# One weight unit in six of the expert stage: its low part from GpSimd instead of VectorE

**Profiler page.** The page is one execution under the profiler, slowest core; times in us unless marked ns, Lnnn a source line. Parts: engine busy times, 40 slices in busy tenths (PEclk is TensorE's granted clock), DMA queues, the critical chain, the costliest instruction groups (busy, mean ns, idle before and its releaser), DMA issues.

```text
span 1540.0 us, 20357 instructions
## 1 busy us (share of the span) xinstructions
PE 1497.4 (97%) x7614; PEld 1272.8 (83%) x7614; DVE 1175.3 (76%) x836; ACT 956.2 (62%) x733; POOL 32.0 (2%) x47
## 2 busy tenths in 40 slices
PE   7999999999999899999999999999999999999996
PEld 7987789999798688888888888888888888888885
DVE  4456554444656688898888889889889889888887
ACT  4334444344444477777767777777777777776774
POOL 1001200000000200000000000000000000000000
PEclk9999999999999899999999999999999999999998
DMA  9654555555453559999999999999999999998992
GB/s 331 212 168 156 200 189 171 187 190 190 158 200 110 206 209 364 383 321 378 379 323 373 370 335 363 376 339 352 376 365 332 362 380 322 376 380 323 373 369 102
DMA packets 207801, 446.27 MB, mean 290 GB/s; under 512 B 7040, under 2 KB 45952, under 8 KB 207760
## 3 DMA queue, kind: packets, MB, share of 16 engines
q1 hardware_dynamic: 205936, 439.38, 79.1%
q0 software_dynamic: 1824, 6.33, 1.2%
HBM read 444.63 MB, written 1.05 MB: 289 GB/s over the span
## 4 chain that ended last, share of the span: by engine, by line
PE 90%; DVE 6%; issue 2%; ACT 1%; DMA 1%; DVEq 0%; POOL 0%; SPq 0%; POOLq 0%; ACTq 0%
PE ps L1225 28%; PE ps L1227 28%; PE ps L1226 28%; DVE wlo L328 3%; PE ps L1601 1%; DMA raw<-in_ret_w_in 1%; PE ps L1567 1%; PE ps L1568 1%; DVE h L846 0%; ACT whi L321 0%; PE ps L1559 0%; DVE centred L837 0%; DVE h L829 0%; DVE xg L1105 0%; PE ps L1246 0%
## 5 line engine op out<-in xcount | busy, mean ns | idle before, releaser
L328 DVE TENSOR_TENSOR wlo<-raw,whi 128x2048 fp32r<-128x2048 f32 x413 | 942.2, 2292 | 266.3 <-ACT whi L321 266.2
L321 ACT ACTIVATE whi<-raw 128x2048 fp32r<-128x2048 f32 x414 | 793.2, 1918 | 343.6 <-PE ps L1227 338.1
L1225 PE MATMUL ps<-whi,xg_hi 128*128 128x512 f32 x896 | 354.4, 396 | 0.2 <-DVE xg_lo L803 0.2
L1227 PE MATMUL ps<-whi,xg_lo 128*128 128x512 f32 x896 | 349.8, 390 | 0.0
L1226 PE MATMUL ps<-wlo,xg_hi 128*128 128x512 f32 x896 | 349.2, 390 | 0.0
L1227 PEld LDWEIGHTS ps<-whi,xg_lo 128*128 128x128 f32 x896 | 168.3, 188 | 35.7
L1226 PEld LDWEIGHTS ps<-wlo,xg_hi 128*128 128x128 f32 x896 | 168.5, 188 | 33.5
L1225 PEld LDWEIGHTS ps<-whi,xg_hi 128*128 128x128 f32 x896 | 168.4, 188 | 33.4 <-issue 0.3
L1225 PE MATMUL ps<-whi,gT_hi 128*128 128x512 f32 x448 | 175.3, 391 | 0.0
L1227 PE MATMUL ps<-whi,gT_lo 128*128 128x512 f32 x448 | 174.6, 390 | 0.0
L1226 PE MATMUL ps<-wlo,gT_hi 128*128 128x512 f32 x448 | 174.4, 389 | 0.0
(11 more groups left out here) (186 smaller groups left out, 1231.5 us busy)
## 6 DMA issues: line engine op xcount, KB each, us to landing
raw<-in_moe_w_in SPq DMA_DIRECT2D x221, 1024.0 KB, 5.9
raw<-in_moe_w_out SPq DMA_DIRECT2D x112, 1024.0 KB, 5.3
raw<-in_ret_w_in SPq DMA_DIRECT2D x24, 1024.0 KB, 6.1
raw<-in_ffn_w_in SPq DMA_DIRECT2D x22, 1024.0 KB, 5.0
raw<-in_ffn_w_out SPq DMA_DIRECT2D x11, 1024.0 KB, 4.8
raw<-in_ret_w_out SPq DMA_DIRECT2D x8, 1024.0 KB, 4.7
raw<-in_kv_w SPq DMA_DIRECT2D x8, 1024.0 KB, 5.2
raw<-in_moba_w_q SPq DMA_DIRECT2D x4, 1024.0 KB, 5.3
```

Source lines behind the costliest of these rows:

```text
L321: nc.scalar.activation(whi[:, u % SPLIT, :], src, ACT.Copy).then_inc(hi_done, 1)
L328: nc.vector.tensor_tensor(wlo[:, u % SPLIT, :], src, whi[:, u % SPLIT, :].bitcast(F32), ALU.subtract).then_inc(lo_done, 1)
L1225: pe.matmul(dst, a_hi, b_hi, start=start, stop=False, skip_group_check=True)
L1227: return pe.matmul(dst, a_lo, b_hi, start=False, stop=stop, skip_group_check=True)
```

**Old kernel.**

- time, median of 3: 1542.62 us (1540.09 to 1546.54)
- span of the profiled execution: 1540.0 us
- PE busy: 1497.4 us (97%)
- DVE busy: 1175.3 us (76%)
- ACT busy: 956.2 us (62%)
- POOL busy: 32.0 us (2%)
- low parts on VectorE (L328), 413: 942.2 us, 2292 ns each
- high parts on ScalarE (L321), 414: 793.2 us, 1918 ns each
- chain that ended last, by engine: PE 90%, DVE 6%, issue 2%, ACT 1%, DMA 1%

**Computes.**

```python
def swiglu(x, w_in, w_out):
    gate, up = jnp.split(x @ w_in, 2, axis=-1)
    return (jax.nn.silu(gate) * up) @ w_out

def moe_swiglu(x, router, w_in, w_out):
    ...
    for e in range(N_EXPERTS):            # 8; hidden width 3584
        out = out + gates[:, e:e + 1].astype(x.dtype) * swiglu(xt, w_in[e], w_out[e])
```

**Patch.** In the first pass, unit 3 of every block of 6 (counted from the stage's first unit; 56 units in all) gets its low part from GpSimd (`pool_split_lo`), which counts it in a semaphore of its own, `pool_lo_done`. VectorE skips the unit and adds 2 to `lo_done` with the unit after it. TensorE waits for `pool_lo_done` ahead of such a unit, and SyncE waits for both ahead of the load that reuses its `raw` slot.

```diff
+    POOL_PART = 3
...
-        def load_unit(sp, u, r, src, rows, back=RAW):
+        def load_unit(sp, u, r, src, rows, back=RAW, pool_round=None):
             if u >= RAW or not isinstance(r, int):
                 sp.wait_ge(lo_done, number(u - back + 1, r))
+            if pool_round is not None:
+                sp.wait_ge(pool_lo_done, pool_round)
...
-        def write_lo(dve, u, r, src):
+        def write_lo(dve, u, r, src, units=1):
             dve.wait_ge(hi_done, number(u + 1, r))
             nc.vector.tensor_tensor(wlo[:, u % SPLIT, :], src,
-                                    whi[:, u % SPLIT, :].bitcast(F32), ALU.subtract).then_inc(lo_done, 1)
+                                    whi[:, u % SPLIT, :].bitcast(F32), ALU.subtract).then_inc(lo_done, units)
...
+            def pool_split_lo(u, r, src):
+                pool.wait_ge(hi_done, number(u + 1, r))
+                pool.tensor_tensor(wlo[:, u % SPLIT, :], src, whi[:, u % SPLIT, :].bitcast(F32),
+                                   ALU.subtract).then_inc(pool_lo_done, 1)
+
+            pool_split_lo(U_MOE + POOL_PART, 0, kept[:, POOL_PART - FIRST_KEPT, :])
+            with pool.Fori(1, NEB * EX) as r:
+                pool_split_lo(U_MOE + POOL_PART, r, raw[:, (U_MOE + POOL_PART) % RAW, :])
...
-            def job(j, first=False, last=False):
+            def job(j, pooled, first=False, last=False):
                 def split(i, b=0):
+                    if pooled and i == POOL_PART:
+                        return
+                    units = 2 if pooled and i == POOL_PART + 1 else 1
...
-            def unit_ready(u, r=0):
-                pe.wait_ge(lo_done, number(u + 1, r))
+            def unit_ready(u, r=0, pooled=False):
+                if pooled and (u - U_MOE) % 6 == POOL_PART:
+                    pe.wait_ge(pool_lo_done, (u - U_MOE) // 6 + 1 + r)
+                else:
+                    pe.wait_ge(lo_done, number(u + 1, r))
```

More of the change, by code:

```diff
@@ L206, in build @@
         lo_done = sem("lo_done")
+        pool_lo_done = sem("pool_lo_done")
         unit_used = sem("unit_used")
@@ L321, in write_hi, with split_lo @@
             nc.scalar.activation(whi[:, u % SPLIT, :], src, ACT.Copy).then_inc(hi_done, 1)
-        def split_lo(dve, u, r=0):
-            write_lo(dve, u, r, raw[:, u % RAW, :])
-        def write_lo(dve, u, r, src):
+        def split_lo(dve, u, r=0, units=1):
+            write_lo(dve, u, r, raw[:, u % RAW, :], units)
+        def write_lo(dve, u, r, src, units=1):
             dve.wait_ge(hi_done, number(u + 1, r))
             nc.vector.tensor_tensor(wlo[:, u % SPLIT, :], src,
-                                    whi[:, u % SPLIT, :].bitcast(F32), ALU.subtract).then_inc(lo_done, 1)
+                                    whi[:, u % SPLIT, :].bitcast(F32), ALU.subtract).then_inc(lo_done, units)
         def moe_source(i, e, b):
@@ L401, in kept_loads, with job_loads, pool_split @@
                                  ).then_inc(kept_landed, 16)
-            def job_loads(e, j, first=False, last=False):
+            def job_loads(e, j, pooled, first=False, last=False):
+                def pool_split(i, n):
+                    return n if pooled and i % 6 == POOL_PART else None
                 def block_loads(b, parts, back=RAW):
                     for i in parts:
-                        load_unit(sp, U_MOE + i - 6, NEB * j + b, *moe_source(i, e, b), back)
+                        n = NEB * j + b
+                        load_unit(sp, U_MOE + i - 6, n, *moe_source(i, e, b), back,
+                                  pool_split(i, n + i // 6 - 1) if back == RAW else None)
                 if first:
@@ L414, in job_loads @@
                 else:
-                    load_unit(sp, U_MOE + 3, NEB * j, *moe_source(3, e, 0))
+                    load_unit(sp, U_MOE + 3, NEB * j, *moe_source(3, e, 0), RAW, pool_split(3, NEB * j))
                 with sp.Fori(3 if first else 1, NEB) as b:
@@ L423, in pass_loads @@
             def pass_loads(first):
+                if first:
+                    sp.wait_ge(pool_lo_done, NEB * EX)
                 first_loads(0, U_MOE, NEB * first)
@@ L426, in pass_loads @@
                     kept_loads()
-                job_loads(0, first, first=True)
+                job_loads(0, first, first == 0, first=True)
                 with sp.Fori(1, EX - 1) as e:
-                    job_loads(e, e + first)
-                job_loads(EX - 1, EX - 1 + first, last=True)
+                    job_loads(e, e + first, first == 0)
+                job_loads(EX - 1, EX - 1 + first, first == 0, last=True)
             pass_loads(0)
@@ L1147, in add_scattered @@
                                                op0=ALU.mult, op1=ALU.add, accum_out=row_sums).then_inc(summed, 1)
-            def job(j, first=False, last=False):
+            def job(j, pooled, first=False, last=False):
                 def split(i, b=0):
+                    if pooled and i == POOL_PART:
+                        return
+                    units = 2 if pooled and i == POOL_PART + 1 else 1
                     if first and isinstance(b, int) and 0 <= 6 * b + i - FIRST_KEPT < KEPT:
-                        write_lo(dve, U_MOE + i, NEB * j + b, kept[:, 6 * b + i - FIRST_KEPT, :])
+                        write_lo(dve, U_MOE + i, NEB * j + b, kept[:, 6 * b + i - FIRST_KEPT, :], units)
                     else:
-                        split_lo(dve, U_MOE + i, NEB * j + b)
+                        split_lo(dve, U_MOE + i, NEB * j + b, units)
                 def block(b, splits):
@@ L1194, in jobs_from @@
             def jobs_from(start):
-                job(start, first=True)
+                pooled = start == 0
+                job(start, pooled, first=True)
                 with dve.Fori(start + 1, start + EX - 1) as j:
-                    job(j)
-                job(start + EX - 1, last=True)
+                    job(j, pooled)
+                job(start + EX - 1, pooled, last=True)
             jobs_from(0)
@@ L1570, in scatter, with moe_in_product @@
                 last.then_inc(scattered, 1)
-            def moe_in_product(u, r, part, first_of=None):
+            def moe_in_product(u, r, part, pooled, first_of=None):
                 for q in range(2):
@@ L1576, in moe_in_product @@
                         pe.wait_ge(xg_lo_done, 2 * first_of + q + 1)
-                    unit_ready(u + q, r)
+                    unit_ready(u + q, r, pooled)
                     for c in range(4):
@@ L1583, in moe_in_product, with moe_out_product @@
                     last.then_inc(unit_used, 1)
-            def moe_out_product(u, r, first, last_k, parts=(0, 1), buf=0):
+            def moe_out_product(u, r, first, last_k, pooled, parts=(0, 1), buf=0):
                 for q in parts:
-                    unit_ready(u + q, r)
+                    unit_ready(u + q, r, pooled)
                     for c in range(2):
@@ L1602, in transposes_g, with moe_block, job @@
                 last.then_inc(gT_done, 1)
-            def moe_block(j, b, first, parts=(0, 1)):
+            def moe_block(j, b, first, pooled, parts=(0, 1)):
                 n = NEB * j + b
                 pe.wait_ge(e_silu, n)
-                moe_in_product(U_MOE - 2, n, 0)
+                moe_in_product(U_MOE - 2, n, 0, pooled)
                 transposes_g(n - 1)
-                moe_in_product(U_MOE, n, 1)
+                moe_in_product(U_MOE, n, 1, pooled)
                 pe.wait_ge(gT_lo_done, n)
-                moe_out_product(U_MOE + 2, n, first, False, parts)
-            def job(j, last_job=False):
-                moe_in_product(U_MOE, NEB * j, 0, first_of=j)
+                moe_out_product(U_MOE + 2, n, first, False, pooled, parts)
+            def job(j, pooled, last_job=False):
+                moe_in_product(U_MOE, NEB * j, 0, pooled, first_of=j)
                 pe.wait_ge(y_lo_done, 2 * j + 2)
@@ L1617, in job @@
                 scatter(j, 0)
-                moe_in_product(U_MOE + 2, NEB * j, 1)
+                moe_in_product(U_MOE + 2, NEB * j, 1, pooled)
                 pe.wait_ge(summed, T * j + 1)
@@ L1623, in job @@
                 last.then_inc(selT_done, 1)
-                moe_block(j, 1, True)
+                moe_block(j, 1, True, pooled)
                 with pe.Fori(2, NEB - 1) as b:
-                    moe_block(j, b, False)
+                    moe_block(j, b, False, pooled)
                 n = NEB * j + NEB - 1
-                moe_block(j, NEB - 1, False, (0,))
+                moe_block(j, NEB - 1, False, pooled, (0,))
                 transposes_g(n)
@@ L1633, in job @@
                     gather(j + 1)
-                moe_out_product(U_MOE + 2, n, False, False, (1,))
+                moe_out_product(U_MOE + 2, n, False, False, pooled, (1,))
                 if not last_job:
@@ L1637, in job @@
                 pe.wait_ge(gT_lo_done, n + 1)
-                moe_out_product(U_MOE + JOB_UNITS - 2, NEB * j, False, True, buf=1)
```

(6 more changed lines are left out.)

**Outcome.** The kernel now needs 5.2% more time.

The changed kernel takes 1621.47 us (median of 4, 1620.37 to 1622.20) against 1541.36 us before (median of 4 in the same comparison): 1.0516 times as long, 95% interval 1.0500 to 1.0532. The spans of the two profiled executions differ by as much, 1618.5 and 1540.0 us.

A forecast was written before the change was run, and what follows sets the result against it. TensorE was taken as the bound, busy 199.02 of 200 us. 72 us inside the blocks and 6 us for opening units made 78 us, plus 3 us for VectorE held up; predicted 1624 us, from 1600 to 1650.

The forecast's parts named there:

- VectorE's hold: Expert stage: GpSimd's subtraction delays VectorE's next low part by about 2 us, mostly covered by TensorE's lateness; 3 us added.
- Moving work off VectorE gains nothing: Expert stage: taking work off VectorE gains next to nothing, as its 2.29 us per unit fits inside TensorE's 2.72 us.
- GpSimd's price: GpSimd's low part of a unit takes 4.54 us, against 2.29 us on VectorE.
- The way out that had been named: GpSimd alone needs under 3 us, fits the window, about 1541 us; chance of within 0.5% was 0.03.
- the first term: Units inside the blocks: 48 begin some 1.5 us late each, 72 us.
- the other two: 8 units that open an expert lose perhaps 0.7 us each, 6 us; VectorE being held up adds 3 us.
- VectorE's margin: VectorE's next low part ends about 2 us later; TensorE is late by nearly as much, and VectorE's margin takes the rest.
- The later reload: Reloading the unit's slot later costs nothing, as it has several units of lead.

**Why the prediction was right about the time, and where its terms were off.**

**What sets the time.** The main cause of the 80 us is that TensorE waits for GpSimd's low part. In the changed kernel's list of who waited for whom it does so 49 times:

```profile
PEld ps L1253 <- POOL wlo L526: 76.7, 49, 1.7
PE ps L1253 <- POOL wlo L526: 56.2, 49, 1.2
```

Columns are who waited for whom, total us, times, longest us. The first row is the load ahead of the unit's first matmul: it puts a 128x128 block of tokens into TensorE, and the unit's columns then move past it, 512 at a time (the tokens are not the moving operand). The reason is the one that was forecast: with three slots, TensorE has two units of other work, 5.44 us, between setting a slot free and needing it filled. ScalarE's 1.92 us and about 0.5 us of hand-overs and of a slower first matmul leave 3.0 us for the low part. VectorE's 2.29 us fit, GpSimd's 4.60 us do not: 1.57 us lost in a block. This was tested from both sides: with GpSimd doing half of the columns (2.40 us) and every wait kept, the kernel took 1542.28 us; with that half followed by small operations that nothing uses, up to 4.7 us, so that TensorE waited as long but VectorE's low parts kept their 2.29 us, it took 1617.45 us. What the wait does not explain is VectorE's hold at the job ends, 6 us (below).

**Moving work off VectorE gains nothing: right.** With GpSimd doing half of its unit's columns and the other half left out, VectorE's busy time in the profile was 1062.5 us instead of 1175.3, and the time was the same (ratio 0.9995, 0.9985 to 1.0005).

**GpSimd's price: right.** The forecast took 4.54 us from the single such operation in the old kernel; the 55 of the new one took 4.64 us on average, and 4.59 to 4.60 us in the middle of a job. The way out that had been named, that GpSimd alone needs under 3 us, is thereby gone; half of the columns took 2.40 us and ended before VectorE's next low part began. Of the 0.1 to 0.3 us that had been allowed for TensorE to start behind it, 0.06 us showed, and about 0.1 us in a slower first matmul. The Trainium skill, in "GPSIMD Engine Reference", section 3.1, has 4497 ns on GpSimd and 2293 ns on VectorE for an elementwise addition of two operands at 2048 floats; the trace agrees, with 4.54 us and 2.29 us for a subtraction.

**The sum: three terms off, which partly cancel.** The forecast had 48 units at 1.5 us, 8 that open a job at 0.7 us, and 3 us for VectorE: 81 us. The nearness of 81 to the measured 80 us is in part luck: the first term was some 8 us too large, the other two together some 5 us too small.

- It counted too many units. In a job's last block TensorE does the transposes and the gather of the next expert's tokens just ahead of this unit, and in the trace it doesn't wait for GpSimd there. Five blocks of each job pay, 40 x 1.57 = 63 us. Only the last job, which gathers nothing, pays in its last block too, 1 us.
- An opening unit pays 1.0 us, not 0.7: the interval from its high part to that of the next block's unit rises from 18.8 to 19.8 us. 8 x 1.0 = 8 us. About 0.3 us of it comes from a hold the other way round: GpSimd begins here while VectorE's low part still has 0.44 us to go, and takes 4.91 us instead of 4.60.
- VectorE's hold costs nothing inside a job, as forecast, but it does at a job's end. There the held low part delays VectorE's copy of the next expert's gathered tokens, and TensorE waits 1.35 us for it instead of 0.49 us: 7 x 0.86 = 6 us, twice the 3 us allowed. With VectorE not held and the wait kept, TensorE's wait at this place was 0.40 us.

```profile
1069.15 0.66 PE L1591 MATMUL ps<-ident,xg 128*128 128x128 f32 x4 [1.35 <-DVE xg L1128]
...
1078.23 2.29 DVE L333 TENSOR_TENSOR wlo<-raw,whi 128x2048 fp32r<-128x2048 f32 x1 [0.20 <-ACT whi L325]
...
1080.08 4.91 POOL L526 TENSOR_TENSOR wlo<-raw,whi 128x2048 fp32r<-128x2048 f32 x1 [16.53 <-ACT whi L325]
...
1085.05 0.50 PE L1253 MATMUL ps<-whi,xg_hi 128*128 128x512 f32 x1 [0.71 <-POOL wlo L526]
```

These rows of the changed kernel's timeline are the end of one job and the opening unit of the next. Before, the first of them had this:

```profile
1029.66 0.66 PE L1559 MATMUL ps<-ident,xg 128*128 128x128 f32 x4 [0.49 <-DVE xg L1105]
```

Together 63 + 1 + 8 + 6 = 78 us, of the 78.5 us by which the profiled spans differ.

**VectorE's margin: the conclusion held, its reason was thin.** The forecast said that TensorE's lateness would cover the held-up low part. Inside a job it does (in one block ready at 1047.34, needed at 1048.10). But the two delays are close: the same GpSimd work with no matmul waiting for it still took 1590.42 us, because VectorE's next low part took 4.04 us instead of 2.29. When GpSimd's work was broken up so that VectorE wasn't held, and still no matmul waited for it, the kernel took 1542.77 us. The wait alone cost 74 us (with GpSimd's count about 0.1 us later than in the change), the hold alone 48, both together 80: inside a job the longer one hides the shorter, and only at a job's end does the hold add to it.

**The later reload costs nothing: right.** In the kernel of 1542.77 us just named, the reload of the `raw` slot still waited for GpSimd's count, which came 4.8 us after the high part, and the time was that of the kernel before (ratio 0.9993, 0.9983 to 1.0004).

**What to carry to other kernels.**

Before a step of a ring of buffers goes to a slower engine, don't ask whether that engine is free; ask how long the ring gives the step: (slots - 1) units of the bound engine, less the other steps of the chain. Here that was 3.0 us, and what went beyond it came back once per block, in five of seven blocks of a job: 0.46 us a block for 3.51 us on GpSimd, 1.57 us for 4.60. A step that is shared with a slower engine fits if it is cut to that window: half a unit on GpSimd (2.40 us) was free of cost, three quarters and a whole were not. Only a ring of three slots was measured. And when one delay is taken away, look for the second that stood behind it before counting the gain.

**What the runs showed of the hardware.**

A VectorE subtraction of two SBUF tiles that starts while GpSimd subtracts two SBUF tiles does not run at half speed beside it: it takes 4.01 us instead of 2.29 and ends 2.16 us after GpSimd does, 0.13 us less than a wait to GpSimd's end and then a run of 2.29 us would give. At half speed for the 1.85 us beside GpSimd it would have taken an estimated 3.2 us. It goes the other way too: where GpSimd's subtraction began 0.44 us before the end of VectorE's, it took 4.91 us instead of 4.60, 0.31 us longer and again 0.13 us less than a full wait. Beside GpSimd's tables, which read nothing from SBUF, VectorE's subtraction took 2.29 us. VectorE's multiplication with one operand in PSUM took 0.69 us beside GpSimd's subtraction, as it did alone.

```profile
1041.40 0.69 DVE L1159 TENSOR_TENSOR hid<-act,ps 128x512 f32<-128x512 f32 x1 [0.80 <-PE ps L1255]
```

This row of the changed kernel's timeline lies wholly inside GpSimd's 1040.58 to 1045.18. The Trainium skill, in "SBUF — State Buffer", section "Who interferes with whom", says that a VectorE instruction with two SBUF inputs contends with a GpSimd instruction that reads SBUF and not with one that only writes it, and that the shared pair of ports is an exclusive lock; the 4.01 us beside the subtraction, the 2.29 us beside the tables and the 4.91 us of GpSimd agree. I had not expected how much that lock is worth by itself: 48 us here for 56 operations that no matmul waited for.
